# Index scores and the choice of keys moved under the gather of v rows, in a two-layer decoder trunk

### What does this kernel compute?

```python
h = rms_norm(x) * (1.0 + sc1) + sh1
q, k, v, qi, ki, wi, cu = jnp.split(h @ w_in[l], offs, axis=-1)
q = partial_rope(rms_norm(q, q_norm_g[l]), cos, sin)
k = partial_rope(rms_norm(k, k_norm_g[l]), cos, sin)
...
# attention, by blocks of 128 queries
dots = jnp.einsum('bqhd,bkd->bqhk', qib, k_idx) * idx_scale
score = jnp.einsum('bqh,bqhk->bqk', wb * w_scale, jax.nn.relu(dots))
_, sel = lax.top_k(where(causal, score, -inf), 64)
p = softmax(einsum(qb, k[sel]) * attn_scale);  o = einsum(p, v[sel])
...
x = x + g1 * (concat(rms_norm(attn), rms_norm(conv)) @ w_out[l])
h2 = rms_norm(x) * (1.0 + sc2) + sh2
# experts, by blocks of 128 tokens
q = (h2 @ w_q).reshape(...);  s = einsum(q, sub_keys)
# top 16 of each half, then of their sums -> e, g = softmax(top_s)
act = gelu(einsum('btd,bthkd->bthk', h2, exp_u[e]))
y = einsum('bthk,bthkd->btd', g * act, exp_v[e])
x = x + g2 * y
```

### What does the change do?

In parts 2 to 4, VectorE computes the index scores and the choice of the keys (`index_scores`, `select`) at the start of `attend`, after the coefficients of the part before, and no longer between dots. In parts 3 and 4 it does there the norms and the rotation of q and k (`qk_norms`) too, and TensorE turns q and k there (`turn_qk`). The first two groups of index dots stay in `first`, later in it; their rectifying by ScalarE is split. TensorE's groups of v sums are placed by a new table `V_GROUPS`, and it goes on to group 22, before 20, ahead of the wait for the chosen experts. The squares of q and k go to `gy`, in two steps. ScalarE's part of the diff is cut to its new order.

```diff
@@ -60,6 +60,7 @@
 ROW_BLOCKS = (4, 5, 10, 11)
 FIRST_DOTS = (0, 14, 30, 46)
 TAP_STEPS = (24, 18)
+V_GROUPS = [((3, 4), 5, (6, 6, 7), 8), ((4, 5, 6, 7), 7, (7, 8, 8), 9)]
 
 ADA = {
     (0, "pre"): [(0, 0), (0, 1)],
@@ -166,22 +167,25 @@
                 project(p)
             job("iT", p)
             job("kiT", p)
-            for n in CHUNKS[t]:
-                job("dot", l, n)
-            job("qT", p)
-            job("kT", p)
+            if p == 1:
+                job("qT", p)
+                job("kT", p)
         ns = CHUNKS[t]
         if p and t == 0:
             both("sk", p)
         if p:
             ada(p, "S")
             ada(p, "mix")
+            for n in ns:
+                job("dot", l, n)
+            job("coefT", p - 1)
+            if p > 1:
+                job("qT", p)
+                job("kT", p)
         for n in ns[:2]:
             job("S", l, n)
         if p == 0:
             ada(p, "S")
-        else:
-            job("coefT", p - 1)
         for i, n in enumerate(ns):
             job("PT", l, n)
             if i + 2 < len(ns):
@@ -826,6 +830,11 @@
                     turn4(("hT", p, q), [hb[:, (4 * q + i) * P:(4 * q + i + 1) * P] for i in range(4)])
                 pe.wait_ge(hT_ready, 2 * (p + 1))
 
+            def turn_qk(p):
+                pe.wait_ge(qk_ready, p + 1)
+                turn4(("qT", p), [pj[:, i * P:(i + 1) * P] for i in range(4)])
+                turn4(("kT", p), [pj[:, (4 + i) * P:(5 + i) * P] for i in range(4)])
+
             def key_index(p):
                 piece(("ki", p), 0, 16)
                 w = weight_slot(slot_of[use_at[(("ki", p), 0)]])[:, 0:KT * (DH + NI)]
...
@@ -896,12 +903,9 @@
                     turn4(("iT", p), [pj[:, (8 + i) * P:(9 + i) * P] for i in range(4)])
                     turn4(("kiT", p), [pj[:, 12 * P:13 * P]])
                     conv(p, 6)
-                    pe.wait_ge(idxT_ready, 2 * (p + 1))
-                    index_dots()
                     conv(p, 7)
-                    pe.wait_ge(qk_ready, p + 1)
-                    turn4(("qT", p), [pj[:, i * P:(i + 1) * P] for i in range(4)])
-                    turn4(("kT", p), [pj[:, (4 + i) * P:(5 + i) * P] for i in range(4)])
+                    if p == 1:
+                        turn_qk(p)
 
                 ns = CHUNKS[t]
                 if p:
@@ -909,10 +913,12 @@
                         subkey_turns()
                     ada(p, "S")
                     ada(p, "mix")
-                pe.wait_ge(qkT_ready, 2 * (p + 1))
-                for n in ns[:2]:
-                    logits(p, n)
-                if p == 0:
+                    pe.wait_ge(idxT_ready, 2 * (p + 1))
+                    index_dots()
+                if p == 0:
+                    pe.wait_ge(qkT_ready, 2 * (p + 1))
+                    for n in ns[:2]:
+                        logits(p, n)
                     ada(p, "S")
                     pe.wait_ge(conv_dve, 2)
                     pe.wait_ge(conv_pool, 1)
@@ -926,6 +932,9 @@
             def start_v(p):
                 pe.wait_ge(coef_ready, p + 1)
                 turn4(("coefT", p), [coef[:, :]])
+                if p == 0:
+                    pe.wait_ge(qkT_ready, 2 * (p + 2))
+                    logits(p + 1, CHUNKS[(p + 1) % 2][0])
                 pe.wait_ge(spread_ready, p + 1)
                 if p:
                     pe.wait_ge(y_taken, p)
@@ -936,25 +945,33 @@
             def second(p):
 
                 l, t = divmod(p, 2)
+                at = V_GROUPS[t]
                 if p:
-                    v_to(p - 1, 1)
-                    attend(p, (1, 2, 2, 3))
+                    v_to(p - 1, 2)
+                    if p > 1:
+                        turn_qk(p)
+                        v_to(p - 1, 3)
+                        pe.wait_ge(qkT_ready, 2 * (p + 1))
+                        logits(p, CHUNKS[t][0])
+                    logits(p, CHUNKS[t][1])
                     v_to(p - 1, 3)
+                    attend(p, at[0])
+                    v_to(p - 1, at[1])
                 pe.wait_ge(mixed_ready, p + 1)
                 for q in range(2):
                     turn4(("mT", p, q), [hb[:, (4 * q + i) * P:(4 * q + i + 1) * P] for i in range(4)])
                 pe.wait_ge(mixedT_ready, 2 * (p + 1))
                 if p:
-                    proj_wide(("outs", p), hT, [lambda n=n: v_to(p - 1, n) for n in (4, 4, 5)])
+                    proj_wide(("outs", p), hT, [lambda n=n: v_to(p - 1, n) for n in at[2]])
                 else:
                     for b in range(2):
                         proj(("out", p, b), hT)
                     ada(p, "out")
-                v_to(p - 1, 6)
+                v_to(p - 1, at[3])
                 pe.wait_ge(h2_ready, p + 1)
                 for q in range(2):
                     turn4(("h2T", p, q), [hb[:, (4 * q + i) * P:(4 * q + i + 1) * P] for i in range(4)])
-                v_to(p - 1, 7)
+                v_to(p - 1, at[3] + 1)
                 pe.wait_ge(h2T_ready, 2 * (p + 1))
                 pe.wait_ge(skT_ready, 4 * (l + 1))
                 if p:
@@ -979,15 +996,15 @@
                 else:
                     for j in range(2):
                         proj_turned_wide(("wqs", p, j), hT,
-                                         [lambda n=n: v_to(p - 1, 4 * j + n) for n in (8, 9, 10)])
-                        v_to(p - 1, 4 * j + 11)
+                                         [lambda n=n: v_to(p - 1, at[3] + 4 * j + n) for n in (2, 3, 4)])
+                        v_to(p - 1, at[3] + 4 * j + 5)
                         subkeys(2 * j)
                         subkeys(2 * j + 1)
                 ada(p, "tail")
                 if p == 0:
                     turn_h(1)
                     project(1)
-                v_to(p - 1, 20)
+                v_to(p - 1, 22)
                 pe.wait_ge(sel_ready, 4 * (p + 1))
                 turn4(("eT", p), [expert[:, :]])
                 v_to(p - 1, 32)
@@ -1099,6 +1116,26 @@
                 evac(("k", p), pj[:, AW:2 * AW], proj_ready)
                 make_diags(p, 10, 11)
 
+            def copy_qT(p):
+                evac(("qT", p), qT, qkT_ready, src=four)
+
+            def copy_kT(p):
+                t = p % 2
+                evac(("kT", p), kT[:, :, t * P:(t + 1) * P], qkT_ready, src=four)
+
+            def rectify(p, ns):
+
+                l = p // 2
+                for n in ns:
+                    name = ("dot", l, n)
+                    o = wait_full(act, name)
+                    b, k = bank(name)
+                    if n >= 2:
+                        act.wait_ge(relu_used, 6 * l + n - 1)
+                    act.activation(relu[:, n % 2, :], o, ACT.Relu, scale=float(DH) ** -0.5).then_inc(free[b], 1)
+                    act.wait_ge(free[b], k)
+                    act.sem_inc(relu_ready, 1)
+
             def first(p):
                 l, t = divmod(p, 2)
                 if t == 0:
@@ -1117,17 +1154,6 @@
                 if p != 1:
                     copy_h(p)
 
-                def rectify():
-                    for n in CHUNKS[t]:
-                        name = ("dot", l, n)
-                        o = wait_full(act, name)
-                        b, k = bank(name)
-                        if n >= 2:
-                            act.wait_ge(relu_used, 6 * l + n - 1)
-                        act.activation(relu[:, n % 2, :], o, ACT.Relu, scale=float(DH) ** -0.5).then_inc(free[b], 1)
-                        act.wait_ge(free[b], k)
-                        act.sem_inc(relu_ready, 1)
-
                 def copy_subkeys():
                     for n in range(4):
                         evac(("skT", p, n), skT[:, 4 * n:4 * n + 4, :].rearrange("p g n -> p (g n)"), skT_ready)
...
@@ -1165,10 +1190,17 @@
                     act.copy(hb[:, AW:D], ps[:, CONV_BANK, :]).then_inc(conv_taken, 1)
                     ada(p, "S")
                     ada(p, "mix")
+                    rectify(p, CHUNKS[t][:2])
 
             def attend(p):
                 l, t = divmod(p, 2)
                 ns = CHUNKS[t]
+                if p > 1:
+                    copy_qT(p)
+                if p:
+                    rectify(p, ns[2:])
+                if p > 1:
+                    copy_kT(p)
                 for n in ns:
                     _, heads, nk = HEAD_SETS[n]
                     act.wait_ge(logits_ready, 6 * l + n + 1)
@@ -1377,10 +1409,11 @@
             def qk_norms(p):
                 t = p % 2
                 dve.wait_ge(proj_ready, 5 * p + (5 if p else 4))
-                sq = hb[:, :].rearrange("p (h d) -> p h d", d=DH)
+                sq = gy[:, :].rearrange("p (h d) -> p h d", d=DH)
                 qk = pjh[:, 0:16, :]
-                seq_(tt(sq, qk, qk, ALU.mult))
-                seq_(dve.tensor_reduce(halfv[:, 0:16], sq, AX.X, ALU.add))
+                for h in (0, NH):
+                    seq_(tt(sq, qk[:, h:h + NH], qk[:, h:h + NH], ALU.mult))
```

(27 more changed lines are left out.)

### What does the profiler show before the change?

How to read it: one execution, slowest core, us unless ns; L and a number is a source line. 1 busy time by engine, 2 the same in 40 slices (tenths; PEclk the granted TensorE clock), 3 DMA queues, 4 the chain that set the end, 5 groups by cost and what they waited for, 6 DMA issues and landing times.

```text
span 1843.7 us, 20689 instructions
## 1 busy us (share of the span) xinstructions
PE 1038.8 (56%) x7409; PEld 615.5 (33%) x7409; DVE 1070.3 (58%) x2929; ACT 275.9 (15%) x761; POOL 1018.6 (55%) x1133
## 2 busy tenths in 40 slices
PE   4989893305985568741498548840598440003554
PEld 3666762302562145631255115640245000000111
DVE  1664899995174067876518436799517429993000
ACT  3131243202010023500201002520201000000000
POOL 2520535573543764545455675457456677776774
PEclk9989997656996779865698769875699665556888
DMA  9864999998999999999999999999899899999998
GB/s 351 309 231 164 377 404 357 358 410 318 374 409 387 409 409 403 402 409 409 357 390 409 399 409 405 409 381 410 349 358 409 332 409 410 409 410 409 409 409 328
DMA packets 199175, 696.13 MB, mean 378 GB/s; under 512 B 23958, under 2 KB 23974, under 8 KB 199074
## 3 DMA queue, kind: packets, MB, share of 16 engines
q0 software_dynamic: 148080, 538.24, 73.8%
q1 hardware_dynamic: 50994, 156.58, 22.3%
HBM read 693.70 MB, written 1.05 MB: 377 GB/s over the span
## 4 chain that ended last, share of the span: by engine, by line
DMA 29%; PE 26%; DVE 23%; POOL 13%; issue 7%; ACT 2%; SPq 0%; DVEq 0%; ACTq 0%; POOLq 0%
DMA rows<-in_peer_u,u_at 12%; DMA rows<-in_peer_v,v_at 12%; DVE rows L1291 9%; PE ps L783 8%; POOL rows L593 7%; POOL rows L601 6%; PE ps L738 6%; PE ps L713 3%; PE ps L686 3%; DMA wring<-in_w_in 2%; DMA spread_c<-in_w_ada 2%; PE ps L632 1%; ACT hT L1034 1%; DMA wring<-in_w_ada 1%; PE ps L728 1%
## 5 line engine op out<-in xcount | busy, mean ns | idle before, releaser
L1291 DVE CUSTOM_DVE_ANT_0 rows<-rows,ps 128x1024 f32<-128x1024 f32 x512 | 606.3, 1219 | 222.1 <-DMA rows<-in_peer_u,u_at 210.0
L593 POOL DMA_INDIRECT rows<-in_peer_u,u_at x512 | 484.4, 946 | 408.0 <-DVE dots L1291 220.5
L601 POOL DMA_INDIRECT rows<-in_peer_v,v_at x512 | 486.3, 950 | 345.3 <-PE ps L783 212.2
L783 PE MATMUL ps<-rows,spread_c 128*32 128x512 f32 x2048 | 330.4, 777 | 191.8 <-DMA rows<-in_peer_v,v_at 191.7
L783 PEld LDWEIGHTS ps<-rows,spread_c 128*32 128x32 f32 x2048 | 70.2, 128 | 410.6 <-issue 406.3
L632 PE MATMUL ps<-ident,coef 128*128 128x128 f32 x4 | 1.9, 476 | 355.7 <-DVE coef L1616 355.7
L738 PEld LDWEIGHTS ps<-hT,wring 128*128 128x128 f32 x1248 | 147.5, 198 | 23.6 <-issue 23.6
L738 PE MATMUL ps<-hT,wring 128*128 128x128 f32 x1248 | 152.7, 284 | 0.0
L713 PE MATMUL ps<-wring,hT 128*128 128x512 f32 x288 | 137.7, 624 | 15.9 <-DMA wring<-in_w_in 10.7
L764 PE MATMUL ps<-diag_eq,hc 128*128 128x128 f32 x744 | 108.6, 314 | 53.4 <-ACT diag_eq L1068 53.4
L764 PEld LDWEIGHTS ps<-diag_eq,hc 128*128 128x128 f32 x744 | 104.5, 227 | 60.7 <-ACT diag_eq L1068 58.9
(11 more groups left out here) (221 smaller groups left out, 1160.5 us busy)
## 6 DMA issues: line engine op xcount, KB each, us to landing
wring<-in_w_in SPq DMA_DIRECT2D x43, 1024.0 KB, 13.5
wring<-in_w_ada SPq DMA_DIRECT2D x37, 1024.0 KB, 12.8
wring<-in_peer_wq SPq DMA_DIRECT2D x32, 1024.0 KB, 9.5
wring<-in_w_out SPq DMA_DIRECT2D x13, 1024.0 KB, 13.4
rows<-in_peer_u,u_at POOLq DMA_INDIRECT x512, 12.8
rows<-in_peer_v,v_at POOLq DMA_INDIRECT x512, 8.9
rows<-in_w_ada SPq DMA_DIRECT2D x6, 1024.0 KB, 14.5
spread_c<-in_w_ada SPq DMA_DIRECT2D x5, 1024.0 KB, 6.2
```

Of the source, the lines that this page charges most:

```text
L593: pool.indirect_dma_start(row(n), None, u_rows, bass.IndirectOffsetOnAxis(ap=u_at[:, p % 2, k:k + 1], axis=0)).then_inc(row_landed[n % SLO ...
L601: pool.indirect_dma_start(row(n), None, v_rows, bass.IndirectOffsetOnAxis(ap=v_at[:, p % 2, tok:tok + 1], axis=0)).then_inc(row_landed[n % ...
L783: ins = pe.matmul(ps[32 * g:32 * g + 32, YB + q, :], spread_c[:, g, a, :], row(n)[:, q * 512:q * 512 + 512], start=a == 0, stop=a == 31)
L1291: dve.tensor_tensor_reduce(out=row(n), in0=row(n), in1=h2_shown, scale=1.0, scalar=0.0, op0=ALU.mult, op1=ALU.add, accum_out=dots[:, k:k + ...
```

### How fast was the old version?

| | |
|---|---|
| time, median of 3 runs | 1847.77 us (1842.09 to 1852.98) |
| the profiled execution: its time, its span | 1845.45 us, 1843.7 us |
| busy: PE, DVE, ACT, POOL | 1038.8, 1070.3, 275.9, 1018.6 us |
| moved by DMA | 696.13 MB, mean 378 GB/s |
| most that a slice of the span shows | 410 GB/s |
| norms and rotation of q and k, DVE, part 3 | from 753.39 to 762.12 us |
| index scores, DVE, part 3 | from 778.11 to 781.46 us |
| rounds on 256 keys, each replacement | 408 ns |

### What was predicted before the run?

The prediction took DMA, 696 MB at about 409 GB/s, to bound the kernel where the change acts. Its terms, -14.5 - 29 + 35, gave about -9 us: 1,839 us, range 1,822 to 1,856.

### Faster or slower?

Slower: a run takes 0.68% more time than it did.

The changed kernel takes 1859.22 us (median of 12 runs, 1855.14 to 1863.07) against 1846.51 us for the kernel before (12 runs, 1840.03 to 1853.29). The ratio is 1.0068, 95% interval 1.005 to 1.0086: about 12.7 us slower. The forecast was 1,839 us, range 1,822 to 1,856.

What follows compares the result with a forecast made beforehand.

Steps and rivals of the forecast that it cites:

- That DMA bounds the kernel: Where the change acts, DMA sets the pace: 696 MB at about 409 GB/s, 1,702 us of the 1,844 us span.
- What is won in the halves that gather u rows: Under the u gathers of parts 1 and 3, most of 11.5 us and some 3 us of DMA come back: -14.5 us.
- That the gaps at attention and output projection would mostly come back, 29 us: In the v halves, summing 5 to 7 groups instead of 3 wins back most of 12, 7 and 10 us lost.
- That the longer chain costs 35 us at the ends of the v halves: At the end of each v half, 10 to 15 us of new idle DMA, 35 us together.
- The lengths of the chain: VectorE's path from coefficients to chosen experts grows by 12 us in part 2, 17 in part 3, 20 in part 4.
- The other side: Parts 3 and 4: full 17 and 20 us idle DMA, few middle gaps regained, 1,860 us; slower by over 0.5%: 0.18.
- A delay of the next u gather: Within the 1,860 us case: the longer chain also delays the next u gather and the weights behind it.

Runs made afterwards that it cites:

- parts 3 and 4 alone moved: Parts 3 and 4 as in the changed kernel, part 2 as in the kernel before: 1866.19 us, ratio 1.0118 to the kernel before.
- part 2 alone moved: Kernel before with only part 2's index scores and choice of keys moved, with its new v-sum placement: 1839.8 us, ratio 0.9967.

### Why was the prediction wrong?

The forecast was about 9 us faster; the kernel became 12.7 us slower, ratio 1.0068 (1.005 to 1.0086). Below, a v half is a stretch in which the v rows of one part are gathered, named by the part whose attention and choice of experts run beside it ("beside part 4"); the chain is the time from the coefficients to the chosen experts in it.

**The main cause.** In parts 3 and 4 the norms and the rotation of q and k (8.7 us of VectorE, with TensorE's turns behind them) now stand between the coefficients and the attention. Until the attention runs, TensorE may sum only three groups of v rows; the 13 slots stay full and the gather stops. With the norms, rotation and turns alone put back between the dots the kernel took 1839.46 us, ratio 0.9985 in place of 1.0068: 15 us back, more than the whole loss. The runs form a ladder: the new places of the v sums alone, ratio 1.0009 (no difference); the index scores and the choice of keys moved as well, 0.9985 (the intervals hardly tell the two apart); the norms, rotation and turns of parts 3 and 4 moved as well, 1.0068. It is the last step that costs. By parts it reads the same: with parts 3 and 4 alone moved 1866.19 us against 1846.35, with part 2 alone moved 1839.8.

Lost DMA time, the time by which DMA stays behind its full 409.5 GB/s, shows where. Around attention and projections it went from 8.2 to 15.2 us beside part 3 and from 12.8 to 20.0 us beside part 4, and with the norms put back to 6.7 and 13.0 us.

**A second loss, at the wait for the experts.** Beside part 4 the gap at TensorE's last wait went from 8.7 to 14.4 us. Letting the sums run to group 26 ahead of this wait closes it with the chain as long as it was: 1842.22 us, ratio 0.9983, 15.6 us faster than the kernel after. But the same edit gives the kernel before 5 us too, and this gap was as large, 14.8 us, with the new places of the sums alone and no work moved. So its growth comes with the new places of the sums, not with the moved work.

**That DMA bounds the kernel: right in the main.** The forecast called it 409 GB/s "almost all the time"; 18 of the 40 slices of the page before show 409 or 410, and the mean is 378. That idle DMA is what costs is shown by the run to group 26: it closed one gap of 14 us, left the chain as long, and the kernel was 15.6 us faster. The Trainium skill, page "Perfetto Trace Analysis", section "Roofline", says that a core active alone is bounded by its 16 DMA engines, about 435 GB/s. This trace holds 409 to 410 GB/s, 6% below. The Trainium skill, page "DMA: Bandwidth & Descriptors", section "Issuing engines are not separate DMA queues", says that DMAs of all issuing engines interleave on the same 16. The traces are in line with it: gathers (538 MB) and weights (157 MB) together never pass 411 GB/s in a slice.

**What is won in the halves that gather u rows: right, a little smaller.** Forecast 14.5 us; the lost DMA time there fell by 9.6 us in part 1 and 2.8 us in part 3, 12.4 together. In the u half of part 2 only 1.8 us were lost to begin with, so taking the norms, scores and choice of part 3 off VectorE had nothing to win there. With the norms put back the halves of parts 2 and 3 lose 1.8 and 0.6 us: VectorE had the room.

**That the gaps at attention and output projection would mostly come back, 29 us: the step that failed.** These gaps grew instead, from 35.1 to 46.9 us over the three v halves. The forecast compared the number of groups summed there (5 to 7 instead of 3) with the gaps of before, as if the chain around them stayed; and it took all of the 29 us into its sum where it had said "most". But the new work stands in front of the attention: in part 4 the first maximum of the logits comes 25.2 us behind the coefficients, 3.0 before, and in that time TensorE may sum three groups, 12 row tiles, while DMA at 409.5 GB/s brings a row tile of 524 KB in 1.28 us, 17 to 20 of them. GpSimd waited 10.28 us for a slot there and 13.71 us after group 7. The new places alone, with nothing moved, won 4.8 us of the gap beside the work of part 3, but only 1.7 beside part 2 and 0.4 beside part 4, and no time (1846.76 us, ratio 1.0009): sums inside the attention waited up to 3.81 us for a row.

**That the longer chain costs 35 us at the ends of the v halves: failed too, the other way.** The end gaps grew by 5 us in all, from 12.5 to 17.5. The forecast took one wait, 13.22 us in part 4, for all three halves, but TensorE did not wait for the experts in part 2 and waited 4.45 us in part 3. And the end gap does not follow the chain: with the norms put back part 4's chain was 7.7 us shorter and TensorE's last wait was 17.59 us, 17.55 with them moved. What stands ahead of the attention is paid at the attention. The two wrong terms nearly cancelled: -29 and +35 were forecast for the v halves, +6 in all, and the trace shows some +12 and +5, together +17 (47.7 to 65.0 us).

**The lengths of the chain: right in number, partly by luck.** 12, 17 and 20 us were forecast for parts 2, 3 and 4, and 13.2, 16.5 and 20.9 measured. But the new places of the sums, which the forecast did not count here, lengthen the chain by 14.0, 5.8 and 15.7 us with no work moved, and the two do not add up. In part 4 the stretch from the first maximum of the logits to TensorE's turn of the joined heads took 24.5 us in the kernel before, 43.1 with the new places alone and 27.1 in the kernel after: behind the moved work the rows have landed, and TensorE waits 0.46 us for them in this stretch, where it waits up to 3.81 us for one group with the new places alone.

**The other side.** The strongest way to a slower kernel was named as the full chain of parts 3 and 4 standing as idle DMA with little of the middle gaps won, 1,860 us; being slower by over 0.5% had been given 0.18. Its direction is what happened, and 1859 us is near its number, but not by its terms: lost DMA time grew by 6.3 and 13.0 us in those halves, not by 17 and 20. A delay of the next u gather was part of that way and is not the cause: with the sums let on to group 26 the experts of part 4 came as late and the time was back.

**Left open.** The trace of the changed kernel explains 5 us, its timed runs show 12.7. The trace with parts 3 and 4 alone moved, whose own time (1866.38 us) agrees with its timed runs, loses 39.6 us beside part 4 against 34.5, so the missing part may lie there; no trace shows it. The moved work with the old places of the sums was not tried, so what it costs without them is not known, and the norms were not put back apart from TensorE's turns.

### What carries over to other kernels?

Where a transfer is the bound and its buffers are freed in program order by another engine, price a change gap by gap: at each point where the freeing engine waits, the work that the transfer can still do against the time until that wait ends. Moving work out of a half in which the transfer already runs full wins nothing, however busy the engine is. Moved ahead of a wait at which buffers are held it can cost its full length, as the norms did here, some 7 to 8 us in each of two halves. A chain that is longer as a whole need not cost as much: here 16.5 and 20.9 us more chain lost 6.3 and 13.0 us. And when a hold point is moved, ask whether what is placed inside the chain will itself have to wait: more sums ahead of the wait for the experts won time here, more sums inside the attention did not.

### What did the runs show of the hardware?

No gap in the traces is made up by a faster stretch behind it: no slice of 46 us in any of the eight shows more than 411 GB/s. Nor does the gather's issue run far ahead. GpSimd's gathers start 1.24 us apart when nothing holds them (0.94 us of issue and 0.30 us between), and the data of one takes 1.28 us at 409.5 GB/s:

```profile
1328.78 0.94 POOL L605 DMA_INDIRECT rows<-in_peer_v,v_at  x1 [0.30 <-issue]
1330.03 0.94 POOL L605 DMA_INDIRECT rows<-in_peer_v,v_at  x1 [0.30 <-issue]
```

Unexpected was how little the length of a chain says by itself. Taking 7.5 and 7.7 us of norms out of two chains lost 8.1 and 6.8 us less DMA time, but with part 2 alone moved the chain of part 2 grew by 15.6 us and its half lost no more than before (16.3 us, 16.8 before).
